# The first stage of a hybrid gMLP and latent-attention layer, rebuilt: bf16 modulation products, staging places and casts in another order

### Which function is being tuned?

```python
mod = silu(cond) @ w_ada + b_ada                  # cond: c for latents, c_ctx for prompt tokens
shift, scale, gate = split(mod, 3)
h = rmsnorm(x, norm_g) * (1 + scale) + shift      # 1024 features
u, v, g_a, c_q, c_kv, k_rope, g_b = split(h @ w_in)
a_out = gelu(u) * (w_s @ rmsnorm(gelu(v), g_v) + b_s) * silu(g_a)   # 128-token chunks, 4 heads
q     = rmsnorm(c_q, q_norm_g) @ w_uq             # 4 heads, 128 nope + 64 rope
ckv   = rmsnorm(c_kv, kv_norm_g)
attn  = softmax((qn @ kn.T + qr @ kr.T) * scale) @ vv   # keys: own tokens, and 512 cached for latents
y     = rmsnorm(x + gate * (concat(a_out, attn * silu(g_b)) @ w_o), final_g)
```

### What does the change do?

- The modulation: VectorE and GpSimd cast each chunk of `w_ada` to bf16 (half each, into two alternating places), and TensorE multiplies with the chunk as the stationary operand and the two conditioning columns moving, so that the result stands in columns at once. `modT` is gone; `modx` does its additions and products.
- The loads: the places of `u` and `ck` are swapped; `g_v`, `kv_norm_g` and the latents of group 1 are loaded by SyncE before or beside the last weights, two of the latents' tiles into places of their own; `w_uqn` and `w_uk` come as f32 by SyncE and are cast by GpSimd.
- GpSimd's early DMAs (cached keys, rope tables, `w_uv`) are issued later; `cache` moves to group 2, `wprep` to behind `u` of group 0.
- The casts of VectorE and ScalarE stand at other points of their programs, and group 0 has a plan of its own, in which `xst` of group 1, and `gb` and `q`, stand elsewhere.

```diff
@@ -31,6 +31,14 @@
     nxt = g + 1 < NG
+    if g == 0:
+        out = [("v", 0, t) for t in range(4)] + [("u", 0, h) for h in range(4)] + [("wprep",)]
+        out += [("ck", 0, t) for t in range(4)] + [("ckr", 0), ("vr", 0), ("xst", 1, 0)]
+        out += [("ga", 0, 0), ("ga", 0, 1), ("ga", 0, 2), ("ctr", 0), ("ga", 0, 3), ("qr", 0, 0), ("gb", 0, 0),
+                ("q", 0, 0), ("gb", 0, 1), ("q", 0, 1), ("gb", 0, 2), ("qr", 0, 1), ("gb", 0, 3),
+                ("xst", 1, 1), ("mix", 0, 0), ("q", 0, 2), ("trk", 1, 0), ("mix", 0, 1), ("trk", 1, 1), ("q", 0, 3),
+                ("mix", 0, 2), ("trk", 1, 2), ("mix", 0, 3), ("trk", 1, 3)]
+        return out
     out = [("v", g, t) for t in range(4)] + [("u", g, h) for h in range(4)]
@@ -38,6 +46,8 @@
     out.append(("vr", g))
+    if g == 2:
+        out.append(("cache",))
     if g == 1:
@@ -53,8 +63,9 @@
 
-PLAN_A = [("mod",), ("xst", 0, 0), ("xst", 0, 1), ("modT",)] + [("trk", 0, q) for q in range(4)]
-PLAN_A += [("wprep",), ("cache",)]
+PLAN_A = [("mod", kc) for kc in range(8)] + [("modx",)] + [("trk", 0, q) for q in range(4)]
+PLAN_A.insert(0, ("xst", 0, 0))
+PLAN_A.insert(5, ("xst", 0, 1))
 for _g in range(NG):
...
@@ -262,15 +275,18 @@
                   sgb[:, 0:4096].bitcast(F32), sgb[:, 4096:8192].bitcast(F32)]
-        win_st = {"v": (ada_st[0], ada_st[1]), "u": (ada_st[4], ada_st[5]), "ck": (ada_st[2], ada_st[3]),
+        win_st = {"v": (ada_st[0], ada_st[1]), "u": (ada_st[2], ada_st[3]), "ck": (ada_st[4], ada_st[5]),
                   "ga": (ada_st[6], ada_st[7]), "gb": (ada_st[0], ada_st[1])}
-        w_uqnT = vt[0][:, :].bitcast(BF16)
-        w_ukT = vt[1][:, 0:256].bitcast(BF16)
+        w_uqnT = ckvT[:, 0:1024]
+        w_ukT = ckvT[:, 1024:1536]
         idf = rk[0]
         ropeA, ropeB = vt[2], vt[3]
-        w_uqr = vt[2]
+        w_uqr = ckv_tok[:, 0:1024].bitcast(F32)
         cko = QrU[:, 0:1536].bitcast(F32)
-        mod_sb = ut
+        w_uqn_st = KrT[:, 0:2048].bitcast(F32)
+        w_uk_st = ckvT[:, 1536:2560].bitcast(F32)
+        xfar = [ada_st[2][:, 0:D], ada_st[2][:, D:2 * D]]
+        ada_b = [hT[1][:, 0:2048], hT[1][:, 2048:4096]]
 
...
@@ -347,6 +366,15 @@
             return TB.M[name] + 1
+        def x_tile(n):
+            return xfar[n % 2] if n in (6, 7) else xin[n % 2][:]
+        def x_landed(n):
+            if n in (6, 7):
+                return d_xfar[n % 2], 16
+            return d_x[n % 2], 16 * (n // 2 + (1 if n < 6 else 0))
 
@@ -419,26 +447,17 @@
                 if kind == "mod":
-                    pe.wait_ge(a_sc, 1)
-                    for kc in range(8):
-                        pe.wait_ge(d_ada[kc], 16)
-                        for n in range(4):
-                            ins = pe.matmul(banks[n][0:2, :], lhsT=sc_f[:, kc * 2:kc * 2 + 2],
-                                            rhs=ada_st[kc][:, n * 512:(n + 1) * 512], start=(kc == 0),
-                                            stop=(kc == 7))
-                            if kc == 7:
-                                ins.then_inc(F_full, 1)
-                        if kc < 7:
-                            ins.then_inc(e_ada, 1)
-                elif kind == "modT":
-                    bank = open_f(step)
-                    pe.wait_ge(p_id, 1)
-                    for n in range(4):
-                        pe.wait_ge(*fdone(("mod", n)))
+                    kc = step[1]
+                    if kc == 0:
+                        pe.wait_ge(v_scf, 1)
+                    pe.wait_ge(v_mc, kc + 1)
+                    pe.wait_ge(p_mc, kc + 1)
                     for c in range(16):
-                        ins = pe.matmul(bank[:, c * 2:c * 2 + 2], lhsT=mod_sb[0:2, c * 128:(c + 1) * 128],
-                                        rhs=idf[0:2, 0:2], start=True, stop=True)
-                    ins.then_inc(F_full, 1)
+                        ins = pe.matmul(banks[0][:, c * 2:c * 2 + 2],
+                                        lhsT=ada_b[kc % 2][:, c * 128:(c + 1) * 128],
+                                        rhs=sc_b[:, kc * 2:kc * 2 + 2], start=(kc == 0 and c == 0),
+                                        stop=(kc == 7), skip_group_check=True)
+                    ins.then_inc(e_ada, 1)
                 elif kind == "trk":
...
@@ -714,18 +732,13 @@
                         n = 4 * g + t
-                        act.wait_ge(d_x[n % 2], 16 * (n // 2 + 1))
+                        act.wait_ge(*x_landed(n))
                         if g > 0:
                             act.wait_ge(T_full, tfull(("trk", g - 1, 3)))
-                        ins = act.activation(out=xn[t][:], in_=xin[n % 2][:], func=AF.Square, scale=1.0 / 32.0,
+                        ins = act.activation(out=xn[t][:], in_=x_tile(n), func=AF.Square, scale=1.0 / 32.0,
                                              accum_out=ss[:, n:n + 1])
                     chained(ins)
                     rstd(4 * g + 2 * half, 2, a_rx)
-                elif kind == "modT":
-                    for n in (1, 3):
-                        act.wait_ge(F_full, ffull(("mod", n)))
-                        act.activation(out=mod_sb[0:2, n * 512:(n + 1) * 512], in_=fbank(("mod", n))[0:2, :],
-                                       func=AF.Copy).then_inc(fdone(("mod", n))[0], 1)
                 elif kind == "trk" and step[2] % 2 == 1:
...
@@ -760,18 +771,16 @@
                         act.wait_ge(*fdone(("mix", g - 1, 3)))
-                    else:
-                        act.wait_ge(F_full, ffull(("modT",)))
                     act.activation(out=ut[:, h * 512:(h + 1) * 512], in_=fbank(step),
                                    func=AF.Gelu_apprx_tanh).then_inc(fdone(step)[0], 1)
-                    if g == 0 and h == 3:
+                    if g == 0 and h == 1:
                         cast("ck")
-                        cast("ga")
-                        cast("gb")
                 elif kind == "ck":
                     _, g, t = step
                     n = 4 * g + t
                     bank = fbank(step)
+                    if g == 0 and t == 2:
+                        cast("ga")
                     act.wait_ge(F_full, ffull(step))
@@ -794,6 +803,8 @@
                     act.activation(out=sga[h % 2][:, :], in_=fbank(step), func=AF.Silu).then_inc(fdone(step)[0], 1)
+                    if g == 0 and h == 1:
+                        cast("gb")
                 elif kind == "gb":
@@ -903,14 +914,20 @@
                         n = 4 * g + t
-                        dve.tensor_scalar_mul(out=xn[t][:], in0=xin[n % 2][:],
+                        dve.tensor_scalar_mul(out=xn[t][:], in0=x_tile(n),
                                               scalar1=rst[:, n:n + 1]).then_inc(v_xn, 1)
-                elif kind == "modT":
-                    for n in (0, 2):
-                        dve.wait_ge(F_full, ffull(("mod", n)))
-                        dve.tensor_copy(out=mod_sb[0:2, n * 512:(n + 1) * 512],
-                                        in_=fbank(("mod", n))[0:2, :]).then_inc(fdone(("mod", n))[0], 1)
-                    dve.wait_ge(F_full, ffull(step))
+                elif kind == "mod":
+                    kc = step[1]
+                    if kc == 0:
+                        dve.wait_ge(a_sc, 1)
+                        dve.tensor_copy(out=sc_b[:], in_=sc_f[:]).then_inc(v_scf, 1)
+                    dve.wait_ge(d_ada[kc], 16)
+                    if kc >= 2:
+                        dve.wait_ge(e_ada, kc - 1)
+                    dve.tensor_copy(out=ada_b[kc % 2][:, 0:1024], in_=ada_st[kc][:, 0:1024]).then_inc(v_mc, 1)
+                elif kind == "modx":
+                    step = ("mod",)
+                    dve.wait_ge(e_ada, 8)
                     dve.wait_ge(d_small, 48)
...
@@ -960,24 +976,29 @@
                                           op0=ALU.mult).then_inc(fdone(name)[0], 1)
-                    cast("u")
                 elif kind == "cache":
                     tb = tbank[TB.T[step] % 2]
...
                     dve.tensor_copy(out=KrT[:, TS:NKEY], in_=tb[:, 512:1024]).then_inc(tdone(step)[0], 1)
-                    cast("ck")
-                    cast("ga")
-                    cast("gb")
                 elif kind == "v":
                     _, g, t = step
+                    if g == 0 and t == 0:
+                        cast("v")
+                        cast("u")
                     dve.wait_ge(p_sq, 4 * g + t + 1)
                     n = 4 * g + t
...
                                       axis=AX.X).then_inc(v_vs, 1)
+                    if g == 0 and t == 3:
+                        cast("ck")
                 elif kind == "ckr":
                     g = step[1]
+                    if g == 0:
+                        cast("ga")
+                    if g == 1:
+                        dve.wait_ge(v_wqr, 1)
                     dve.wait_ge(a_rck, g + 1)
@@ -1024,11 +1045,15 @@
                                           op=ALU.mult).then_inc(v_vn, 1)
```

(94 more changed lines are left out.)

### Where does the old version spend its time?

The page is one execution under the profiler, slowest core; times in us unless marked ns, Lnnn a source line. Parts: engine busy times, 40 slices in busy tenths (PEclk is TensorE's granted clock), DMA queues, the critical chain, the costliest instruction groups (busy, mean ns, idle before and its releaser), DMA issues.

```text
span 700.7 us, 9761 instructions; the slowest of 8 cores (689.6 to 700.7 us)
## 1 busy us (share of the span) xinstructions
PE 600.3 (86%) x2748; PEld 237.2 (34%) x2748; DVE 412.5 (59%) x479; ACT 365.7 (52%) x585; POOL 272.0 (39%) x235
## 2 busy tenths in 40 slices
PE   1898879999969997978999779999999989998663
PEld 0144334445425444433233223333333323333221
DVE  1005255264364445344869996978879695968724
ACT  3104664675474474454545536666575765665422
POOL 4000252524544524544437964434342433443110
PEclk9995989979989999999999989999999999999878
DMA  8999730030130110004982131111111020111312
GB/s 213 322 279 309 255 120 23 1 121 1 16 119 4 16 61 0 1 1 62 218 172 91 61 134 47 60 61 61 61 38 63 22 90 31 60 61 61 121 59 121
DMA packets 19906, 63.35 MB, mean 90 GB/s; under 512 B 4496, under 2 KB 5520, under 8 KB 17808
## 3 DMA queue, kind: packets, MB, share of 16 engines
q1 hardware_dynamic: 14832, 56.32, 23.6%
q0 software_dynamic: 5024, 6.42, 6.6%
HBM read 58.29 MB, written 10.88 MB: 99 GB/s over the span
## 4 chain that ended last, share of the span: by engine, by line
PE 54%; DVE 14%; DMA 10%; issue 10%; ACT 7%; POOL 2%; SPq 0%; POOLq 0%; DVEq 0%; ACTq 0%
PE p_A L406 8%; DVE s_accD L1129 8%; PE p_O L628 7%; PE p_M L680 7%; PE p_A L603 6%; PE p_A L607 4%; DMA s_g_v_bc<-g_v 3%; PE p_O L406 3%; PE p_A L415 3%; DMA s_aout<-w_ada 3%; PE p_M L652 2%; DMA s_xin<-xs 2%; PE p_A L426 2%; PE p_O L415 2%; DVE s_yres L1183 2%
## 5 line engine op out<-in xcount | busy, mean ns | idle before, releaser
L848 ACT ACTIVATE s_PT<-p_A 128x1024 bf16<-128x1024 f32 x160 | 163.2, 1023 | 118.6 <-PE p_A L607 94.1
L1129 DVE TENSOR_TENSOR s_accD<-s_accD,s_PT 128x1024 f32<-128x1024 f32 x104 | 173.6, 1670 | 30.6 <-ACT s_PT L848 25.6
L1296 POOL TENSOR_TENSOR s_accP<-s_accP,s_PT 128x1024 f32<-128x1024 f32 x40 | 93.3, 2333 | 104.9 <-ACT s_PT L848 104.9
L628 PE MATMUL p_O<-s_PT,s_ckv_tok 128*128 128x512 bf16 x320 | 98.1, 389 | 24.7 <-ACT s_PT L848 13.4
L603 PE MATMUL p_A<-s_QpT,s_ckvT 128*128 128x512 bf16 x320 | 97.8, 388 | 0.2
L1214 POOL TENSOR_TENSOR s_sga<-s_vt 128x512 f32<-128x512 f32 x20 | 20.8, 1038 | 94.6 <-ACT s_vt L756 94.6
L607 PE MATMUL p_A<-s_QrR,s_KrT 64*128 64x512 bf16 x256 | 50.8, 394 | 0.0
L628 PEld LDWEIGHTS p_O<-s_PT,s_ckv_tok 128*128 128x128 bf16 x320 | 24.2, 97 | 69.0 <-issue 55.5
L906 DVE TENSOR_SCALAR s_xn<-s_xin,s_rst 128x1024 bf16<-128x1024 f32 x20 | 14.7, 775 | 53.4 <-ACT s_rst L699 53.4
L603 PEld LDWEIGHTS p_A<-s_QpT,s_ckvT 128*128 128x128 bf16 x320 | 31.4, 99 | 40.5 <-issue 5.5
L680 PE MATMUL p_M<-s_w_gate,s_aout 128*128 128x512 bf16 x128 | 33.9, 388 | 12.0 <-DVE s_sgb L1148 9.9
(11 more groups left out here) (235 smaller groups left out, 967.1 us busy)
## 6 DMA issues: line engine op xcount, KB each, us to landing
s_xin<-xs SPq DMA_DIRECT2D x16, 512.0 KB, 4.0
s_xres<-xs SPq DMA_DIRECT2D x16, 512.0 KB, 4.5
ys<-s_yres SPq DMA_DIRECT2D x16, 512.0 KB, 3.0
s_wo_st<-w_o SPq DMA_DIRECT2D x8, 512.0 KB, 3.3
s_xin<-xp SPq DMA_DIRECT2D x4, 512.0 KB, 9.0
s_QpT<-w_ada SPq DMA_DIRECT2D x2, 1024.0 KB, 13.5
s_aout<-w_ada SPq DMA_DIRECT2D x2, 1024.0 KB, 19.4
s_sgb<-w_ada SPq DMA_DIRECT2D x2, 1024.0 KB, 24.8
```

What stands on the lines that cost most here:

```text
L628: ins = pe.matmul(psO[:, hh * 512:(hh + 1) * 512], lhsT=ckv_tok[:, c * 128:(c + 1) * 128], rhs=PT[U % 4][:, hh * 512:(hh + 1) * 512], star ...
L848: act.activation(out=PT[U % 4][:, :], in_=psA[U % 2][:, :], func=AF.Exp).then_inc(a_exp, 1)
L1129: dve.tensor_tensor(out=ad[:, :], in0=ad[:, :], in1=PT[U % 4][:, :], op=ALU.add).then_inc(v_acc, 1)
L1296: pool.tensor_tensor(out=accP[:, :], in0=accP[:, :], in1=PT[U % 4][:, :], op=ALU.add).then_inc(p_acc, 1)
```

### What were the times without the change?

| | before |
|---|---|
| time, median of 3 executions (lowest to highest) | 704.05 us (703.73 to 732.83) |
| the profiled execution: its time, span of its slowest core | 702.42 us, 700.7 us |
| spans of the 8 cores | 689.6 to 700.7 us |
| TensorE busy | 600.3 us (86%) |
| VectorE, ScalarE, GpSimd busy | 412.5, 365.7, 272.0 us |

### What was expected?

Before the change, TensorE itself was taken as the limit up to 47 us, with loads saturating the DMA engines. Group 1 would start near 96 instead of 120.75 us: 24 us gained, 2 taken off, 704 - 22 = 682 us, range 673 to 693.

### Faster or slower?

New time over old: 0.9957, so close to no change.

| | before | after |
|---|---|---|
| time, median of 20 executions each, side by side | 703.59 us | 700.52 us |
| ratio, 95% interval | | 0.9957 (0.994 to 0.9974) |
| span of the profiled execution, mean of the 8 cores | 696.9 us | 693.0 us |
| span of its slowest core | 700.7 us | 697.1 us |
| TensorE, VectorE, ScalarE, GpSimd busy | 600.3, 412.5, 365.7, 272.0 us | 572.5, 419.1, 365.6, 287.9 us |

The change makes the kernel 3 us faster (0.4%), where 22 us were forecast.

A forecast was written before the change was run, and what follows sets the result against it.

The forecast's parts named there:

- the four first parts: Group 0's first 128 matmuls, 0.22 us each at full clock, twice that in a first stretch, would end near 79 us.
- The start of group 0: Modulation costs TensorE almost nothing, data there at 38 to 40 us, transposes and `hT` 6 us; start near 48 instead of 61.
- slow start: In a first stretch of group 0, TensorE's matmuls would take twice the 0.22 us they take at full clock.
- The weight: Last weights `gb`: about 23 MB loaded up to them at 327 GB/s, in at 77 us and cast at 79.
- From gb to group 1: gb, q, mix and group 1's transposes took 15 us, would take perhaps 17; group 1 starts near 96 us instead of 120.75.
- What carries over: Behind group 1's start TensorE is busy nearly throughout, so the 24 us gain carries, less 2 us for stalls and slowest-core loads.
- The rival with a low clock: TensorE's clock stays at half through group 0; group 1 starts at 131 us, kernel 714 us; no chance of its own given.

### Why was the prediction wrong?

The forecast was 682 us, 22 us less than before; the kernel took 700.5 us beside 703.6. The direction was right and the size was out of the range of 673 to 693 us. Below, "group 1 starts" means TensorE's first product of group 1 with the weights `v`, and "`gb` 0" its first product of group 0 with the weights `gb`; starts without a core are means over the eight cores of one profiled execution.

**The main cause.** The new plan of group 0 puts the statistics of group 1's last two token tiles behind the last `gb` part in ScalarE's program. TensorE needs these tiles next, so it stood still for 5.3 us on each core, and in the two windows of 10 us from 100 us on its granted clock was 0.58 to 0.71 and 0.57 to 0.83. With this one step moved ahead of the `gb` parts, and nothing else, the two windows showed 0.83 to 1.00 and 1.00, and the kernel took 690.0 us (ratio 0.981 to before, against 0.996): group 1 started 7.6 us earlier, the attention 9.4 us earlier. That is 10 of the 18.5 us between forecast and measurement. The other 8 lie in the four first parts of group 0, and no run took them away.

**The start of group 0: right.** The forecast said that the modulation would cost TensorE nothing and end with its data at 38 to 40 us, and that group 0 would start near 48 us. The last modulation product ended at 39.8 us and group 0 started at 48.2 us on core 2, and 13.2 us earlier than before on the mean of the cores.

**The four first parts: 10 us too short.** The forecast counted TensorE's products (128 at 0.22 us, and 3 us for a slow start) and the arrival of the last weight (77 us) and had `gb` 0 start at 79 us; it started at 89.1. The slow start was right: the first nine products took 0.45 us each. The runs split the 10 us only in part:

- Orders, 3.3 us. ScalarE's cast of `gb`, and VectorE's cast and v products, stood ahead of work that TensorE needed first. With the early statistics, and these moved behind the eviction of the transposed q and the key copies, `gb` 0 started at 85.9 us instead of 89.2; the kernel took 688.1 to 693.1 us beside 690.0, so the time shows no gain, and the mean span fell from 684.1 to 682.3 us.
- The weight, 1.4 us. It was there at 81 to 85 us, depending on the core. The forecast took it that GpSimd's small transfers were gone from this stretch and the loads would run at 327 GB/s; but GpSimd issues the rope tables at 66.5 to 68 us, before the weight is in, and from 70 to 80 us, with the DMA engines busy throughout, core 2 moved 264 GB/s, and 284 GB/s on the mean over the first 90 us. The price of that is small: without any load of that weight `gb` 0 started at 84.5 us, and the mean span was 682.1 us beside 682.3.
- The rest, 5.5 us, is open. In the kernel without that load TensorE (core 2) still waited 3.7 us in five places between the start of group 0 and `gb` 0, for casts by ScalarE and GpSimd and for VectorE, and ran transposes and a q product that the forecast had not counted. Among what the other engines do in program order there are casts of 1.9 us each and table loads of 1.28 us on ScalarE.

In the changed kernel itself the longest wait in this stretch is 4.8 us for GpSimd, whose cast took 3.56 instead of 0.29 us beside VectorE's products. It lay over another wait: with VectorE's products moved away from it, on top of the early statistics, it shrank to 0.6 us, a wait of 5.0 us for ScalarE's eviction of the transposed q stood in its place, `gb` 0 moved by 0.3 us and the time by nothing (690.6 beside 690.0 us).

**From gb to group 1: the step that cost the most time.** Forecast as the 15 us of before plus 2; measured 23.7 us (89.1 to 112.8). The forecast took this stretch over from the kernel before, where the same statistics stood ahead of the `ga` parts, although the diff moves them behind `gb` 3. With them moved forward the stretch took 16.0 us, near the 17 forecast. The 15 us were themselves too low: between the same two starts the kernel before took 19.2 us, with a wait of 2.6 us for the transposed q inside it (core 2), so that the 17 came near in part by luck.

**What carries over: about right once the wait is gone.** The forecast took 2 us off the lead at group 1. With the early statistics the lead went from 15.3 us at group 1 to 14.5 at group 2, 13.2 at the attention and 12.9 in the mean span, a loss of 2.4 us. In the changed kernel it went from 7.7 us to 5.5, 3.8 and 3.9. So about 1.5 us more are lost between group 1 and group 2 where the first products of group 1 run at the low clock, and 1.3 to 1.7 us go between group 2 and the attention in both. In both, the first score product of the attention waits 1.3 us for VectorE's last mix product, which it did not before; the rest of that loss was not traced.

**The rival with a low clock.** The forecast gave 714 us for a clock at half through group 0. TensorE's first nine products of group 0 did run at half pace, up to 52 us, although the column of the granted clock reads 1.00 there; from 60 to 80 us the clock was full, so the rival fell. It was low behind the two long waits: 4.8 us, after which eight products took 2.98 us instead of 1.89, and 5.3 us at the border.

In terms of the sum: group 1 was forecast at 96 us and started at 112.8, 10 us for the four parts and 7 for the border. With a loss of 4.6 us of time behind group 1 (a lead of 7.7 us, 3.1 us of time) where 2 were forecast, that is the difference of 19 us.

### What carries over to other kernels?

When a diff gives one stretch a plan of its own, read for each engine what now stands behind what, and follow the first thing that the next stretch needs back through every program; here one step in the wrong place took 10 of the 13 us that the change gives with the step moved. A stretch priced by products and bytes alone is a lower bound; the casts, table loads and evictions between them come one behind the other on their engine and have to be laid out too. A wait of the critical engine is worth its length only if no other ends just behind it: removing a 4.8 us wait moved the time by nothing, since a wait of 5.0 us stood under it. With both shortened, the part behind them started 3.3 us earlier and the mean span fell by 1.8 us, too little to be seen in the time of the slowest core.

### What did the runs show of the hardware?

- VectorE and GpSimd held each other up. A GpSimd cast of 128x128 took 0.29 us alone and 3.56 us beside four VectorE products and a VectorE cast; it ended at 83.4 us, and VectorE's cast, the fifth operation in a row, at 83.25. Four VectorE products took 2.49 us in that case, and 6.31 us where GpSimd had begun its own products (6.29 us for four) 0.5 us before. The Trainium skill, "SBUF — State Buffer", section "Who interferes with whom", says that a VectorE instruction with two SBUF inputs contends with a GpSimd instruction that reads SBUF, and that a cast, under conditions on its operands, can as well; by that rule, the traces agree. It says further that the loser waits for the other's instruction; here the GpSimd cast lost to five in a row.
- After 40 us of almost no work and a wait of 3.9 us, TensorE's first nine products of group 0 took 0.45 us each, those after 60 us 0.22, while the column of the granted clock read 1.00 for both. It fell behind waits of 4.8 us (0.66 to 0.83 in the window from 80 to 90 us over the eight cores) and of 5.3 us (0.58 to 0.71 in the window from 100 to 110 us).
- A switch of ScalarE's table took 1.28 us wherever it stood. The Trainium skill, "ScalarE: Activation LUTs", section "What ACT_TABLE_LOAD costs", gives 1283 ns for the load, which the traces show, and 1380 ns more for a drain, which they don't: in the chain of the kernel after the load starts at 100.11 us, under 0.1 us behind the squares, and the logarithm at 101.41 us.
- With all eight cores loading at once, core 2 moved 256 to 345 GB/s in the windows of 10 us in which its DMA engines were busy throughout (10 to 80 us), and 284 GB/s on the mean over the first 90 us. The lowest two, 256 and 264, are those in which GpSimd's queue also moved data, 0.13 and 0.50 MB.
